# Row tiles loaded between the query weights and query products taken by channel slices in the first stage of an eight-core encoder layer

## The diff under test

- SP loads the first four row tiles between the parts of the query weights, with a fourth row buffer (`xtok3`), and the first tables ahead of the last two parts.
- ScalarE and VectorE take the row statistics between the query weights in the same order.
- TensorE takes queries 0 to 2 by channel slices (slice outer, block inner), with the first spread of 1/rms ahead of slice 4, then query block 3 alone. The second spread moves from behind job 10 into the middle of job 11.
- The diagonals get homes of their own (one for each half), apart from `kl`.
- Of the second x half, VectorE takes slices 0, 2, 4, 6 and POOL 1, 3, 5, 7. For POOL's slices ScalarE, not POOL, multiplies by the gain.
- VectorE takes the second half's 1/rms after three rotations, not six.
- The masks `log_q` move to the place of the first x slices' weights and load earlier; the first part of the last value weights (`U_Y`) moves to the place of the rotary tables, so that both parts load only after the last rotation (`s_kr` at 12).
- The 24 score pieces start at the end of `x` job 4 and stand where `MAX_AT` puts them: two for each job, three in `y` jobs 3 and 5.

```diff
-SLICES_DVE, SLICES_POOL = (0, 2, 4), (1, 3, 5, 6, 7)
+SLICES_DVE, SLICES_POOL = (0, 2, 4, 6), (1, 3, 5, 7)
...
-FIRST_MAX = FIRST["x"] + 3
+MAX_AT = [(FIRST["x"] + 4, 7)] + [(i, k) for i in range(FIRST["x"] + 5, FIRST["y"]) for k in (3, 7)]
+MAX_AT += [(FIRST["y"] + t, k) for t in range(NT - 1) for k in ((1, 4, 7) if t in (3, 5) else (3, 7))] + [(FIRST["y"] + NT - 1, 3)]
+KEY_RANK_AT = 10
...
-        W_ST = (((157, 8),), ((189, 8),), ((191, 8),), ((173, 8),), ((36.375, 4), (165.5, 4)))
+        W_ST = (((157, 8),), ((189, 8),), ((191, 8),), ((173, 8),), ((133, 4), (165.5, 4)))
-        diag = kl[1].rearrange("p (t n) -> p t n", t=4)
+        diag = [place(f"diag{half}", [P, 4, P], F32, (58.4375, 199)[half]) for half in range(2)]
-        log_q = place("log_q", [P, NQT - 1, S], F32, 133)
+        log_q = place("log_q", [P, NQT - 1, S], F32, 36.375)
...
             sp.wait_ge(s_prod, FIRST["x"])
+            sp.dma_start(log_q[:], logc_q[:, 0:NQT - 1]).then_inc(s_mq, 16)
+            sp.wait_ge(s_kr, N_ROPE)
             for part in range(UNITS[U_Y][2]):
                 load_w(U_Y, part)
-            sp.wait_ge(s_kr, N_ROPE)
-            sp.dma_start(log_q[:], logc_q[:, 0:NQT - 1]).then_inc(s_mq, 16)
...
-                pool.wait_ge(s_xhi, NK + k + 1)
-                pool.tensor_scalar(at_st[:, k, c], at_st[:, k, c], g_attn[:, k:k + 1], None, ALU.mult).then_inc(s_xg, 1)
...
+            for k in range(NK):
+                w_ready(U_Q, k)
+                if k == NK // 2:
+                    pe.wait_ge(s_const, 16)
+                    spread_rrms(0)
+                for b in range(PAIRS - 1):
+                    mm = add_slice(bank(PAIRS + b)[:, 0:NQ], k, channel_passes(U_Q, k, b, slice(0, NQ)))
...
+                    if (i, k) == (3 * PAIRS - 1, NK // 2 - 1):
+                        spread_rrms(1)
...
+                if half and k in SLICES_POOL:
+                    act.wait_ge(s_xhi, NK + k + 1)
+                    act.mul(at_st[:, k, c], at_st[:, k, c], g_attn[:, k:k + 1]).then_inc(s_xg, 1)
```

More of the change, by code:

```diff
@@ L81 @@
 M_EVEN = HA
+R_BANK = (7, 4)
 X_SEMS, W_SEMS = 4, 4
@@ L255, in encoder_kernel @@
         s_xt = [sem(f"x_t_landed{k}") for k in range(X_SEMS)]
-        s_xr = [sem(f"x_rows_landed{i}") for i in range(3)]
+        s_xr = [sem(f"x_rows_landed{i}") for i in range(4)]
         s_w = [sem(f"w_landed{i}") for i in range(W_SEMS)]
@@ L425, in _ @@
             sp.dma_start(idn[:], ident).then_inc(s_idn, 16)
-            for part in range(UNITS[U_Q][2]):
-                load_w(U_Q, part)
+            load_rows(0)
+            load_rows(1)
+            load_w(U_Q, 0)
+            load_rows(2)
+            load_w(U_Q, 1)
+            load_rows(3)
             sp.dma_start(selt[:], sel).then_inc(s_const, 16)
-            for t in range(3):
-                load_rows(t)
             load_tables(0)
-            load_rows(3)
+            load_w(U_Q, 2)
+            load_w(U_Q, 3)
             for k in range(NK):
@@ L728, in spread_rrms @@
                     pe.wait_ge(s_rot, PAIRS + 1)
-                to = bank(7 if half == 0 else 4)
+                to = bank(R_BANK[half])
                 for t in range(4):
-                    mm = pe.matmul(to[:, t * P:(t + 1) * P], ones, diag[:, t], start=True, stop=True)
+                    mm = pe.matmul(to[:, t * P:(t + 1) * P], ones, diag[half][:, t], start=True, stop=True)
                 mm.then_inc(s_rr, 1)
@@ L762, in _, with max_step @@
                         mm.then_inc(s_prod, 1)
-            def max_step(i, place):
-                n = 2 * (i - FIRST_MAX) + place - 1
-                if 0 <= n < len(MAXIMA_A):
+            def max_step(i, k):
+                n = MAX_NO.get((i, k))
+                if n is not None:
                     if n == 0:
@@ L1170, in _ @@
                 w_hi_split(U_K, k)
-            for part in range(UNITS[U_Q][2]):
-                w_hi_split(U_Q, part)
-            for t in range(4):
-                row_squares(t)
+            row_squares(0)
+            row_squares(1)
+            w_hi_split(U_Q, 0)
+            row_squares(2)
+            w_hi_split(U_Q, 1)
+            row_squares(3)
+            w_hi_split(U_Q, 2)
+            w_hi_split(U_Q, 3)
             act.wait_ge(s_rr, 1)
-            act.copy(r_row[:], bank(7)[:, 0:NQ]).then_inc(s_rrow, 1)
+            act.copy(r_row[:], bank(R_BANK[0])[:, 0:NQ]).then_inc(s_cqh, 1)
             for k in range(4):
@@ L1544, in _ @@
                 w_lo_split(U_K, k)
-            for part in range(UNITS[U_Q][2]):
-                w_lo_split(U_Q, part)
-            for t in range(4):
-                rows_rrms(t)
-            scale_tables(0)
-            rotate(0)
-            x_lo(1, SLICES_DVE[0])
-            x_lo(1, SLICES_DVE[1])
-            rotate(1)
-            x_lo(1, SLICES_DVE[2])
-            rotate(2)
+            rows_rrms(0)
+            rows_rrms(1)
+            w_lo_split(U_Q, 0)
+            rows_rrms(2)
+            w_lo_split(U_Q, 1)
+            rows_rrms(3)
+            w_lo_split(U_Q, 2)
+            w_lo_split(U_Q, 3)
+            scale_tables(0)
+            x_lo(1, SLICES_DVE[0])
+            rotate(0)
+            for k in SLICES_DVE[1:]:
+                x_lo(1, k)
+            rotate(1)
+            rotate(2)
+            for t in range(4, NT):
+                rows_rrms(t)
             rotate(3)
@@ L1558, in _ @@
             rotate(5)
-            for t in range(4, NT):
-                rows_rrms(t)
+            scale_tables(1)
             rotate(6)
-            scale_tables(1)
             rotate(7)
```

69 lines of the change are left out of this document (33 added, 36 removed).

## The computation

```python
hn = rmsnorm(x, g_attn)
proj = hn @ w_in                       # query, key, value of mixer A; low-rank query; low-rank key/value; shared rotary key
qa = rope(qa); ka = rope(ka)           # mixer A, 8 heads x 64
o_a = dilated_attention(qa, ka, va)
...                                    # mixer B: multi-head latent attention on the low-rank parts
mix = concat([rmsnorm(o_a, g_out_a), rmsnorm(o_b, g_out_b)]) @ w_o
x = x + mix
...                                    # gated MLP with a width-3 convolution, final rmsnorm
```

## Baseline

| | |
|---|---|
| median of 3 runs (lowest, highest) | 582.74 us (582.04, 584.05) |
| the profiled execution: its time, and its span on core 3 | 582.83 us, 581.0 us |
| spans of the eight cores | 576.4 to 581.0 us |
| busy share of the span: PE, PEld, DVE, ACT, POOL | 89%, 81%, 66%, 51%, 41% |
| chain that ended last, by engine | PE 67%, DVE 12%, ACT 8%, DMA 5%, issue 5%, POOL 2% |
| granted TensorE clock, mean of the core | 0.953 |
| first stage: first matmul, end of the last job | 8.0 us, 180.7 us |

### Its profile

How to read it: one execution, slowest core, us unless ns; L and a number is a source line. 1 busy time by engine, 2 the same in 40 slices (tenths; PEclk the granted TensorE clock), 3 DMA queues, 4 the chain that set the end, 5 groups by cost and what they waited for, 6 DMA issues and landing times.

```text
span 581.0 us, 8132 instructions; the slowest of 8 cores (576.4 to 581.0 us)
## 1 busy us (share of the span) xinstructions
PE 517.8 (89%) x3168; PEld 470.7 (81%) x3168; DVE 384.8 (66%) x506; ACT 293.7 (51%) x518; POOL 241.0 (41%) x163
## 2 busy tenths in 40 slices
PE   4996959679998999949999996988999999999993
PEld 3884749579897888838799995988999999999992
DVE  3639876665644446558446449997778777877774
ACT  4655843812212655546454574356544654465454
POOL 0009631530103351230000347267677667766752
PEclk9998869879998999989999999799999999999997
DMA  8978503302002000250400069022553554454512
GB/s 205 285 226 234 166 0 89 107 4 69 11 1 93 2 0 1 52 96 2 145 1 1 16 203 322 4 93 89 217 205 125 214 205 154 187 218 169 186 44 73
DMA packets 16717, 65.60 MB, mean 113 GB/s; under 512 B 1949, under 2 KB 2717, under 8 KB 12967
## 3 DMA queue, kind: packets, MB, share of 16 engines
q1 hardware_dynamic: 16679, 65.08, 35.1%
HBM read 61.90 MB, written 1.05 MB: 108 GB/s over the span
## 4 chain that ended last, share of the span: by engine, by line
PE 67%; DVE 12%; ACT 8%; DMA 5%; issue 5%; POOL 2%; SPq 1%; ACTq 0%; DVEq 0%; POOLq 0%
PE pair L1006 20%; PE pair L693 12%; PE pair L1067 10%; PE pair L850 10%; PE pair L752 9%; PE pair L706 4%; DMA xtok<-in_xr 2%; DMA at_st<-in_xt 2%; ACT w_hi L1091 1%; DVE rb L1470 1%; ACT khl L1119 1%; DVE xg_lo L1693 1%; DMA w_st<-in_w_in 1%; DVE on L1710 1%; DVE qf L1643 1%
## 5 line engine op out<-in xcount | busy, mean ns | idle before, releaser
L1006 PE MATMUL pair<-xn_hi,wu_hi 128*128 128x258 f32 x336 | 95.7, 285 | 3.1 <-POOL xn_lo L670 1.6
L1006 PE MATMUL pair<-xn_lo,wu_hi 128*128 128x258 f32 x336 | 94.9, 283 | 0.0
L1006 PE MATMUL pair<-xn_hi,wu_lo 128*128 128x258 f32 x336 | 94.8, 282 | 0.0
L648 POOL TENSOR_TENSOR wu_lo<-wu_st,wu_hi 128x1024 fp32r<-128x1024 f32 x22 | 73.8, 3353 | 39.1 <-ACT wu_hi L1349 39.1
L1673 DVE TENSOR_TENSOR wd_lo<-wd_st,wd_hi 128x1024 fp32r<-128x1024 f32 x22 | 68.1, 3093 | 2.5 <-ACT wd_hi L1353 2.0
L1006 PEld LDWEIGHTS pair<-xn_hi,wu_hi 128*128 128x128 f32 x336 | 63.3, 188 | 4.7 <-issue 1.8
L1006 PEld LDWEIGHTS pair<-xn_lo,wu_hi 128*128 128x128 f32 x336 | 63.6, 189 | 0.7
L1006 PEld LDWEIGHTS pair<-xn_hi,wu_lo 128*128 128x128 f32 x336 | 63.7, 190 | 0.0
L1249 ACT ACTIVATE prob<-pair 128x516 f32<-128x516 f32 x64 | 37.5, 600 | 36.6 <-DVE pair L1586 19.1
L752 PE MATMUL pair<-at_hi,w_hi 128*128 128x512 f32 (+1 forms) x112 | 42.4, 379 | 13.1 <-DVE w_lo L1427 8.0
L1407 ACT CAST hh<-hf 128x256 fp32r<-128x256 f32 x22 | 9.0, 409 | 79.2 <-POOL hf L679 79.2
(11 more groups left out here) (229 smaller groups left out, 1461.1 us busy)
## 6 DMA issues: line engine op xcount, KB each, us to landing
wu_st<-in_w_up SPq DMA_DIRECT2D x22, 1024.0 KB, 7.5
wd_st<-in_w_down SPq DMA_DIRECT2D x22, 512.0 KB, 5.1
at_st<-in_xt SPq DMA_DIRECT2D x16, 256.0 KB, 6.4
xtok<-in_xr SPq DMA_DIRECT2D x8, 512.0 KB, 8.4
wo_st<-in_w_o SPq DMA_DIRECT2D x4, 1024.0 KB, 8.0
w_st<-in_w_in SPq DMA_DIRECT2D x6, 512.0 KB, 6.9
w_st<-in_w_in SPq DMA_DIRECT2D x8, 256.0 KB, 7.1
w_st<-in_w_in SPq DMA_DIRECT2D x2, 768.0 KB, 7.0
```

The lines of the kernel that those rows point to most:

```text
L648: pool.tensor_tensor(wu_lo[j % 3][:, 1], wu_st[j % 3][:, 1], wu_hi[j % 3][:, 1].bitcast(F32), ALU.subtract).then_inc(s_ulv, 1)
L1006: mm = pe.matmul(dst, lhs, rhs, start=(k == 0 and m == 0), stop=(k == NK - 1 and m == 2))
```

## Forecast, written ahead of the run

TensorE's wait for the last keys' low halves, ready at T, was taken as the bound. T 2.6 us later and 3.7 gained behind it gave -1.1, so 581.6 us, range 577.8 to 585.0.

## Measured

Change in run time: -0.39%.

The changed kernel takes 581.86 us (median of 20 runs), the kernel before, in the runs beside it, 583.69: a ratio of 0.9961, 95% interval 0.9943 to 0.998, that is 2.3 us less (1.2 to 3.3). The forecast was 581.6. The profiled execution took 582.6 in all with a span of 580.8 on its slowest core, 0, against 582.83 and 581.0 on core 3 before.

The account below looks back on a forecast made before the run.

Parts of the forecast that it names:

- the class that had 0.37: Whole kernel faster by over 0.3%, made up of rivals 1 and 3: chance 0.37.
- Loads and first rotation: Start of the kernel: same bytes reordered, query product by slices costed at nothing, first key rotated at 45.7 us.
- Second half of x: Work split among ScalarE, POOL and VectorE: second rotation ends at 55.0 us, last row statistics at 63.9.
- VectorE's order and the meetings: VectorE's rotations: 34.75 us of work plus 4.2 lost meeting POOL's splits; twelfth rotation at 102.85, 5.5 earlier.
- Rival 1: VectorE's sums fall into gaps between POOL's splits: rotations end at 98.65, time 577.4 us; chance 0.32.
- rival 2: VectorE's chain is longer and the late load passes it on: sign turns behind 103.95, time 585.2 us; chance 0.18.
- The late load: Last value weights load behind the twelfth rotation, ScalarE's cast waits: T at 116.7, 2.6 us later.
- T: Moment when the last keys' low halves are ready for TensorE's first score piece: 114.08 before, 116.7 forecast.
- Behind T: TensorE's stretch after T: 5.7 us less to the end of `x` job 7, 2.0 lost in `y` jobs, net 3.7 gained.
- Rival 3: ScalarE does not wait for the last value weights' load: T at 108.6, time 573.5 us; chance 0.05.
- three signs of being wrong: Cast of last value weights without a wait; twelfth rotation before 101 or behind 105; two rotation sums at bare 0.43 and 0.69.

Follow-up runs that it names:

- Experiment 6: Changed kernel, row tiles loaded behind the query weights again: with first spread behind the query product 585.51 us, ratio 0.9999; with spread left mid-product, no time given.
- Experiment 1: Last value weights loaded early into their own buffer in the changed kernel: 573.84 us, ratio 0.9849; loaded late in the kernel before: T at 119.9, no time given.
- Experiment 2: Changed kernel with score pieces placed as before, first behind `x` job 3, two per job: T to last `y` eviction 66.0 us against 62.8; no kernel time given.
- experiment 7: Changed kernel plus early load of last value weights, GpSimd's splits slice by slice, and last tile's row statistic behind the next rotation: ratio 0.976.

## Afterwards

### Why the prediction held, point by point

- *Time.* 581.6 was forecast and 581.86 measured. The change was forecast as -1.1 us and is -2.3 (1.2 to 3.3 less). That the numbers lie so close is in part luck, as the misses below have both signs. On the mean of the cores the last `y` eviction is 0.7 earlier where 1.1 was forecast, and 0.8 more is gained behind it (399.6 to 398.8), which the prediction had at nothing; why stays open. The 0.39% measured lie just outside the 0.3% within which the forecast put its highest chance, 0.45, in the class that had 0.37; the interval, 0.20 to 0.57%, holds that bound.
- *Loads and first rotation:* 45.7 forecast, 46.0 measured. The position is right, the reasoning incomplete. The step took the query product by slices as costing nothing. Experiment 6 shows that with the spread behind that product the first key comes 2.7 us later; the change avoids this by the spread's place, of which the prediction said nothing. The interleaved loads, which the step worked from, give nothing.
- *Second half of x:* 55.0 and 63.9 forecast, 55.4 and 64.5 measured.
- *VectorE's order and the meetings:* the twelfth rotation 5.5 earlier forecast, 4.9 measured. On core 0 the two meetings cost 1.46 + 1.91 = 3.4 where 4.1 was forecast for them. Their places were right, the sum of key 3 and the third query's. The Trainium skill, "SBUF — State Buffer", section "Who interferes with whom", has the pair exclude each other with the later one waiting for the whole of the first; the trace agrees, as VectorE's sum at 69.84 ends at 71.99, where GpSimd's two splits end at 71.44 (66.78 + 4.66), and with small splits the same sum takes 0.95. Rival 1, no meetings, had 0.32 and didn't occur; nor did rival 2, with 0.18, as the twelfth rotation at 102.8 lies ahead of its 103.95.
- *The late load,* the step that carried the forecast: +2.6 at T forecast, +2.4 measured. The rotations' 5 us are lost in a wait of ScalarE of 7.4 on average. From the end of the twelfth rotation to the start of the cast it is 5.5 (4.2 to 6.6 by core), where 6.25 was taken. So two misses cancel here: 0.6 less from the rotations, and 0.7 less behind them. Experiment 1 shows the cause in both kernels. Loading early is worth 6.5 us of time (0.9961 against 0.9849).
- *Behind T:* -3.7 forecast, -3.1 measured to the last `y` eviction. On the mean of the cores the piece behind `x` job 7 came 17.57 behind T and before 23.05: 5.5 less, where 5.7 was taken. The larger part of the miss is the loss in the `y` jobs, 2.4 where 2.0 was taken. Between the same places, jobs 3 and 5 with three pieces take 6.2 to 6.3 us each where one with two takes 5.1. Of these 1.1 us the wait is 0.3, less than the 0.5 forecast, and the piece itself 0.8, where the prediction read 0.5 off the rows. Experiment 2 puts the old placement back and loses the 3.1.
- *Rival 3* (0.05) did not occur, but its price was right: with the load early, 573.84 against its 573.5.
- *The signs.* None of the three signs of being wrong came. T lies behind 9.67 us of idle time on core 0 and 8.4 on the mean, where 11 was forecast; a further 4.4 us of its idle time stand earlier, at 99.2.

### What to carry to other kernels

When a change moves a load behind the end of a chain to make room, price it by the engine that takes it up and by what is queued on that engine behind it: here the cast of the last value weights, wanted only later, stood ahead of the keys' last halves, and 5 us gained on VectorE became 2.4 us lost at TensorE. A job put ahead of a wait gains only net of what moves with it: here 5.5 us up to the last `x` job, of which 2.4 went again in the `y` jobs. And where VectorE and GpSimd share a stretch, price an order by how many of its instructions meet a long GpSimd instruction, not by its idle time: filling 3.3 us of waiting cost 5.4 in meetings and in a wait for the spread.

### What the runs showed of the hardware

- A diagonal product of 128x128 (one input in SBUF as a tile, one as a scalar column) normally takes 0.29 us; beside GpSimd's splits it took 2.45, 2.46 and 2.44 us, each to 0.1 to 0.2 us behind the end of the split that was running. The earlier trace rows had shown this for instructions with two tiles in SBUF. The Trainium skill, "SBUF — State Buffer", "Who interferes with whom", lists this operation among those that can take the port pair shared with GpSimd in a two-port mode; the trace agrees.
- The same subtraction cut into 8 instructions took GpSimd 5.99 us in place of 4.66 for two, some 0.2 for each of the six further instructions (8.08 in place of 6.84 for the last value weights), and was still the better choice.
- TensorE's granted clock behind T. Busy time by stretch on core 0 of the changed kernel (stretch, length, busy time of PE, PEld, DVE, ACT and POOL with counts, granted clock, DMA share, GB/s):

```profile
116.00:126.00 10.00, 6.39 (x22) 5.65 (x23) 7.93 (x6) 4.01 (x11) 7.13 (x7) 0.50 0.09 26
```

and with the three edits of experiment 7:

```profile
102.00:112.00 10.00, 4.61 (x24) 4.20 (x25) 6.05 (x8) 3.12 (x9) 7.51 (x11) 0.92 0.08 27
```

  In the first, behind 9.67 us of idle time, TensorE is granted 0.50, its lower level (1.2 GHz), all through; in the second, which has waits of 1.58 and 4.32 us, 0.92, so the higher (2.4 GHz) for most of the time. No run varied the idle time alone.
